# The products of key pages and spread queries on GpSimd instead of VectorE, in a decoder step with differential attention

## The edit

GpSimd multiplies each page by the spread query, in the page's buffer, as soon as the page and both halves of the query are there; it goes through the 16 pages in order and counts a semaphore up. VectorE waits for that count and forms the sums only.

```diff
-    vt_mm, vk_s = sem("v_transposed"), sem("vtok_ready")
+    vt_mm, vk_s, pp_s = sem("v_transposed"), sem("vtok_ready"), sem("page_products")
...
     @block.gpsimd
...
+        for n in range(NB * PAGES):
+            b = n // PAGES
+            pool.wait_ge(qb_s, 2 * b + 2)
+            pool.wait_ge(kp_in[n % 2], 16 * (n // 2 + 1))
+            x = ktile[:, n % 2, :, :].rearrange("p h k -> p (h k)")
+            pool.tensor_tensor(x, x, qb[:, b % 2, :], ALU.mult).then_inc(pp_s, 1)
...
     VectorE:
         def page_score(n):
 
             b, pg = n // PAGES, n % PAGES
-            v.wait_ge(qb_s, 2 * b + 2)
-            v.wait_ge(kp_in[n % 2], 16 * (n // 2 + 1))
-            x = ktile[:, n % 2, :, :].rearrange("p h k -> p (h k)")
-            own(TT(x, x, qb[:, b % 2, :], ALU.mult))
+            v.wait_ge(pp_s, n + 1)
             v.tensor_reduce(sT[:, pg, :].rearrange("p (h b j) -> p h b j", h=AH, b=NB)[:, :, b, :],
-                            x.rearrange("p (h j e) -> p h j e", h=AH, j=2), AXX, ALU.add).then_inc(ss_s, 1)
+                            ktile[:, n % 2, :, :].rearrange("p h (j e) -> p h j e", j=2), AXX, ALU.add).then_inc(ss_s, 1)
```

## What the kernel has to compute

```python
k_past = cache_k[page_table].reshape(n_seq, -1, ATTN_N_HEADS, 2, ATTN_HEAD_DIM)
...
s_past = jnp.einsum('bqhjd,bkhjd->bhjqk', q, k_past).astype(jnp.float32) * scale
...
p = jax.nn.softmax(jnp.concatenate([s_past, s_new], axis=-1), axis=-1)
att = (p[:, :, 0] - lam * p[:, :, 1]).astype(v_new.dtype)
```

## Baseline

| | before |
|---|---|
| median of 3 runs | 1694.74 us (1694.65 to 1695.46) |
| profiled execution, its own time / span | 1690.68 / 1688.9 us |
| TensorE matmul busy | 1587.1 us (94%) |
| VectorE busy | 974.9 us (58%) |
| ScalarE busy | 700.3 us (41%) |
| GpSimd busy | 98.3 us (6%), 84 instructions, none from 1000 to 1120 us |
| granted TensorE clock, mean / 1000 to 1120 us | 0.953 / 1.00 |
| product of a page and a query, VectorE | 16 of 1219 ns (median), from 1006.1 to 1109.7 us |
| the same products in the chain of waits, 1000 to 1115 us | three of the pieces listed: 1.24, 1.24 and 1.15 us |

### Profiler output for the unedited kernel

One profiled execution on the slowest core, in us unless ns is written; L12 is line 12 of the kernel. 1 busy time (PEld: TensorE's weight loads), 2 busy tenths in 40 slices (PEclk: granted clock), 3 DMA queues, 4 the chain that ended last, 5 costly groups with the idle time before them and its releaser, 6 DMA issues.

```text
span 1688.9 us, 29691 instructions
## 1 busy us (share of the span) xinstructions
PE 1587.1 (94%) x12274; PEld 1507.3 (89%) x12274; DVE 974.9 (58%) x1579; ACT 700.3 (41%) x1488; POOL 98.3 (6%) x84
## 2 busy tenths in 40 slices
PE   7999788999799999999999999997988999999997
PEld 6999566999699899999999888887878999999997
DVE  6677788789834753245446868761244853245445
ACT  5434322689634542234324535562345542234321
POOL 0001578100000000000000000000000000000000
PEclk8999899999699999999999999996779999999999
DMA  4222000366122222222222134442412222222221
GB/s 149 76 88 88 26 21 7 132 213 245 66 82 95 88 88 76 101 101 90 87 101 88 51 101 151 126 139 75 138 33 93 88 88 76 101 101 89 87 101 52
DMA packets 46089, 160.16 MB, mean 95 GB/s; under 512 B 5122, under 2 KB 7554, under 8 KB 45954
## 3 DMA queue, kind: packets, MB, share of 16 engines
q1 hardware_dynamic: 45954, 158.25, 27.4%
HBM read 142.07 MB, written 16.16 MB: 94 GB/s over the span
## 4 chain that ended last, share of the span: by engine, by line
PE 75%; DVE 14%; DMA 4%; ACT 4%; issue 3%; POOL 1%; SPq 0%; DVEq 0%; ACTq 0%
PE GP L530 17%; PE GP L531 16%; PE GP L532 16%; PE WP L530 5%; PE WP L531 5%; PE WP L532 5%; PE WP L902 2%; DMA sssm<-hs 2%; PE GP L853 2%; DVE wL L1380 1%; DMA hs<-ssm_in 1%; DVE hT L1635 1%; DVE fT L1625 1%; PE WP L875 1%; PE WP L826 1%
## 5 line engine op out<-in xcount | busy, mean ns | idle before, releaser
L530 PE MATMUL GP<-hidH,wH 128*128 128x260 f32 x1408 | 418.4, 297 | 4.6 <-DVE hidL L1562 4.6
L530 PE MATMUL GP<-aH,wH 128*128 128x260 f32 x1376 | 398.2, 289 | 16.9 <-DVE aL L1621 7.5
L531 PE MATMUL GP<-hidL,wH 128*128 128x260 f32 x1408 | 402.3, 286 | 0.0
L532 PE MATMUL GP<-hidH,wL 128*128 128x260 f32 x1408 | 401.7, 285 | 0.0
L531 PE MATMUL GP<-aL,wH 128*128 128x260 f32 x1376 | 392.7, 285 | 0.0
L532 PE MATMUL GP<-aH,wL 128*128 128x260 f32 x1376 | 392.1, 285 | 0.0
L1380 DVE TENSOR_TENSOR wL<-wraw,wH 128x1024 fp32r<-128x1024 f32 x216 | 261.7, 1226 | 90.1 <-ACT wH L1012 89.6
L1012 ACT ACTIVATE wH<-wraw 128x1024 fp32r<-128x1024 f32 x216 | 225.3, 1053 | 149.0 <-DMA wraw<-wblk 148.3
L530 PEld LDWEIGHTS GP<-aH,wH 128*128 128x128 f32 x1376 | 262.8, 191 | 22.6 <-DVE aL L1621 10.6
L530 PEld LDWEIGHTS GP<-hidH,wH 128*128 128x128 f32 x1408 | 269.7, 192 | 10.3 <-DVE hidL L1562 5.5
L531 PEld LDWEIGHTS GP<-hidL,wH 128*128 128x128 f32 x1408 | 270.4, 192 | 1.6 <-issue 1.2
(11 more groups left out here) (266 smaller groups left out, 2353.1 us busy)
## 6 DMA issues: line engine op xcount, KB each, us to landing
wraw<-wblk SPq DMA_DIRECT2D x216, 512.0 KB, 3.3
hs<-ssm_in SPq DMA_DIRECT2D x16, 512.0 KB, 3.8
sssm<-hs SPq DMA_DIRECT2D x16, 512.0 KB, 4.8
ktile<-kcache SPq DMA_DIRECT2D x16, 512.0 KB, 4.0
vtile<-vcache SPq DMA_DIRECT2D x16, 512.0 KB, 5.6
hT<-x_t SPq DMA_DIRECT2D x4, 520.0 KB, 5.6
kt_out<-kT SPq DMA_DIRECT2D x4, 520.0 KB, 6.7
vt_out<-vT SPq DMA_DIRECT2D x4, 520.0 KB, 5.0
```

The source lines that it names most:

```text
L530: pe.matmul(out, lh, rh, start=first, stop=False)
L531: pe.matmul(out, lh, rl, start=False, stop=False)
L532: return pe.matmul(out, ll, rh, start=False, stop=last)
```

## Timing with the edit

Slower: a run takes 0.56% more time than it did.

| | before | changed kernel |
|---|---|---|
| median | 1694.92 us (20 runs) | 1703.16 us (20 runs) |
| ratio to before | 1 | 1.0056, 95% interval 1.0042 to 1.0070 |
| span of the profiled execution | 1688.9 us | 1701.0 us |
| VectorE busy over the span | 974.9 us | 973.3 us |
| GpSimd busy over the span | 98.3 us | 137.1 us |

The kernel is 9.5 us slower (0.0056 x 1694.9; 7.1 to 11.9 by the interval). The ratio and its interval rest on all the runs and are not the quotient of the medians, which lie 8.2 us apart. The loss lies in the stretch that the change touches: from the first load of a key page to the maximum over all page scores, before takes 1121.05 - 980.5 = 140.6 us and the changed kernel 1131.90 - 981.8 = 150.1 us, 9.5 us more. (The two profiled spans differ by 12.1 us; of the rest 1.3 us lie ahead of the stretch and 1.3 us behind it.)

A forecast was written before the change was run, and what follows sets the result against it. TensorE was taken to set the pace in the changed stretch, with 3.15 us idle from 1000 to 1120 us; a third of that counted as won, so 1694.7 - 1.2 = 1693.5 us, range 1690.8 to 1695.8 us.

The forecast's parts named there:

- The step that failed: GpSimd, idle in the attention stretch, takes over the 16 products; 33 to 43 us on an engine with nothing else to do.
- GpSimd's own time: One 128x1024 product on GpSimd, estimated from rows of half this width: 2.1 to 2.7 us, 33 to 43 us in all.
- the product would be ready in time: VectorE reached the product 4.9 us after the query's second half was written; GpSimd's 2.7 us fit, so sums mostly find it ready.
- The way to the slower side that was priced: GpSimd's 2.72 us product late for eight first pages, 1.5 us each, passed to scores: 12 us, 1706.7 us; chance of slower 0.06.
- What the relief is worth: VectorE gives up 19.5 us of products; a third of TensorE's 3.15 us idle time counted as won, about 1.2 us.

## Looking back

### Why the prediction was wrong

The forecast was 1693.5 us, a gain of 1.2 us, and no change beyond 0.2%; measured was a loss of 9.5 us (ratio 1.0056).

**The main cause.** A product of a page and a query on GpSimd reads two operands from SBUF (on-chip memory) for 2.4 us, and a VectorE instruction with two inputs in SBUF that comes during that time stands still until it is over. In the changed kernel the product of two columns in the softmax coefficients rose from 161 to 513 ns on average and up to 2.15 us, the instruction that forms the low part of a 128x1024 block of weights from 1224 to 1861 ns, the combination of the two attention maps from 545 to 864 ns. Shown by three runs: with GpSimd doing the same products on constants beside the unchanged kernel, without any result being waited for in the attention, the time rose by 18.8 us (ratio 1.0111); with GpSimd filling the same space and reading nothing, it did not change (0.9998); with the page's product cut into eight short ones of 458 ns each, the changed kernel was as fast as before (0.9999, interval 0.9983 to 1.0014), though GpSimd worked longer in all.

**The step that failed** put GpSimd's 33 to 43 us of products on "an engine that has nothing else to do" and counted them as free. GpSimd's own time was sized rightly (2.1 to 2.7 us estimated for one product, 2.38 us median, 40.3 us in all); that VectorE would have to stand for it was a term that the sum put at nothing. VectorE gave up 19.5 us of work and got about 18 us of standing back: its busy time went from 974.9 to 973.3 us. And the standing falls where TensorE waits: on the combination and the low part of the weights, behind which the rotation of the keys comes in VectorE's order, and on the short coefficient product, for which ScalarE waits before it prepares what TensorE needs next. TensorE's waits for the rotated keys ahead of a query rose from 1.8 to 5.0 us, those for ScalarE's transposed attention weights from 0.5 to 3.1 us (1000 to 1125 us).

**That the product would be ready in time was right.** The 16 sums waited 0.1 us in all. The way to the slower side that was priced, a late product passed on by VectorE (1706.7 us), came near the measured time by chance: no sum waited for GpSimd's result.

**What the relief is worth** was nearly right. With the products left out altogether the kernel was 2.9 us faster (0.7 to 5.2), where 1.2 us were forecast, which lies inside that interval. What the sum lacked was the other side, the price of GpSimd's reads.

**Where the loss stands on TensorE.** From the first load of a key page to the maximum over all page scores TensorE ran 1025 matmuls in both kernels. The stretch grew by 9.55 us: 7.5 us are idle time (6.8 us before, 14.3 us after) and 2.1 us longer busy time (133.8 and 135.8 us). Most of the longer busy time can be the clock: after TensorE had stood for 2.77 us to 1102.48, behind a combination held to 2.27 us, the granted clock was 0.83 on average from 1100 to 1110 us (1.00 before the change), and matmuls of 260 columns started 0.22 us apart instead of 0.12. If the level was 0.5 (1.2 GHz) for part of these 10 us and full for the rest, 3.4 us ran at half speed and 1.7 us were lost; that is an estimate from the mean clock.

**Left open:** why the load cost 18.8 us beside VectorE's own products and only 9.5 us without them. With them VectorE has 19.5 us more to do and less slack to absorb the standing. The traces show one more difference: beside VectorE's own products the load also held the rotation of the keys, for which TensorE waits (two of its three products rose from 693 to 1244 and from 699 to 1039 ns), while in the changed kernel the rotation kept its length. No run took this apart.

### What to carry to other kernels

Work moved to an idle GpSimd is not free for VectorE: look at which of VectorE's instructions take both inputs from SBUF and will run beside it, and price them with the length of one GpSimd instruction, above all where they are short and others wait for them. Where the move is wanted anyway, cut GpSimd's instruction short: the same work in pieces of 458 ns cost more GpSimd time (66.2 us against 40.3) and gave the 9.5 us back within the noise (ratio to before 0.9999, interval 0.9983 to 1.0014). A busy share does not show this wait, since the instruction that stands counts as busy: compare the mean length of the same group before and after.

### What was not expected of the hardware

An instruction that is held stands until the GpSimd product is over, however short it is itself: a product of 128x2 took 2.15 us instead of 0.16. It is held the other way too: a GpSimd product of 2.38 us took 3.37 us where VectorE's low part of the weights had come first. Being held goes by operands, not by engine: beside a running GpSimd product the maximum from PSUM kept its 0.95 us, and beside GpSimd's writes alone nothing of VectorE's that was compared grew. And between two GpSimd products VectorE does get in: with pieces of 458 ns the coefficients' product took 214 ns on average.
